# Input tiles 4 to 15 transposed by DMA instead of by TensorE, with new instruction orders

## What was changed

For tiles 4 to 15, `xT` on TensorE and its copy on VectorE are gone. SyncE issues a transposing DMA from `xn` straight into the tile's half of `hT` (`hTd`), and the projections wait for its semaphore; so does the next `xsq`, since it writes over `xn`. Tiles 0 to 3 and the sample tile are transposed as before. All engines' orders are new.

```diff
@@ def tensor @@
 def feat(g, r, bp, full, read):
-    w.wait_ge(v_hT, xo(TILES[r][1]) + 1)
+    if r < 2:
+        w.wait_ge(v_hT, xo(TILES[r][1]) + 1)
+    else:
+        w.wait_ge(d_hT[0], 16 * (r - 1))
+        w.wait_ge(d_hT[1], 16 * (r - 1))
...
 def rows(g, i, full, read):
-    w.wait_ge(v_hT, xo(i) + 1)
+    if i < 4 or i == SI:
+        w.wait_ge(v_hT, xo(i) + 1)
+    else:
+        w.wait_ge(d_hT[i % 2], 16 * (i // 2 - 1))
...
 for r in range(2, NR - 1):
     o_turn(r), mix(s), F(r, 0), scores(a), F(r, 1), scores(b), o_u(a), state(r, 0), ZA(r, 0), onT(s), Q(r, 0), out(s, 0), out(s, 1)
-    Q(r, 1), mix(a), state(r, 1), onT(a), o_u(b), ZA(r, 1), ZB(r, 0), mix(b), out(a, 0), out(a, 1), ZB(r, 1), state(r, 2), onT(b)
-    U(r, 0), xT(n0), U(r, 1), state(r, 3), out(b, 0), V(c), V(d), out(b, 1), I(c), xT(n1), I(d)
+    Q(r, 1), mix(a), state(r, 1), onT(a), ZB(r, 0), o_u(b), ZA(r, 1), out(a, 0), out(a, 1), mix(b), ZB(r, 1), state(r, 2), onT(b)
+    U(r, 0), U(r, 1), V(c), state(r, 3), out(b, 0), V(d), out(b, 1), I(c), I(d)
@@ def scalar @@
 def xsq(i):
-    w.wait_ge(t_xT, x)
+    if i > 4 and i != SI:
+        w.wait_ge(d_hT[(i - 1) % 2], 16 * ((i - 1) // 2 - 1))
+    else:
+        w.wait_ge(t_xT, x)
...
 for r in range(2, NR - 1):
-    osq(s), fsq(z), F(r, 0), fsc(z), s0c(r, 0), s0c(r, 1), F(r, 1), osq(a), oq(r, 0), ln(r), ZA(r, 0), fsq(s), Q(r, 0), Q(r, 1)
-    s0c(r, 2), fsc(s), xsq(n0), oq(r, 1), osq(b), s0c(r, 3), ZB(r, 0), ZA(r, 1), exps(r), ZB(r, 1), oq(r, 2), fsq(a), U(r, 0), U(r, 1)
-    fsc(a), oq(r, 3), xsq(n1), gvv(c), gvv(d), vh(c), vh(d)
+    fsq(z), osq(s), F(r, 0), s0c(r, 0), fsc(z), s0c(r, 1), F(r, 1), osq(a), oq(r, 0), ln(r), ZA(r, 0), fsq(s), Q(r, 0), Q(r, 1), xsq(n0)
+    fsc(s), oq(r, 1), s0c(r, 2), osq(b), ZA(r, 1), ZB(r, 0), exps(r), s0c(r, 3), ZB(r, 1), fsq(a), oq(r, 2), U(r, 0), U(r, 1), fsc(a)
+    gvv(c), oq(r, 3), xsq(n1), gvv(d), vh(c), vh(d)
@@ def vector: the copies xT(n0), xT(n1) leave the order, which is new as well @@
...
@@ def gpsimd @@
 for r in range(2, NR - 1):
-    mixB(s), rpow(s), fpow(z), rpow(a), fpow(s), mixB(a), yg(z), rpow(b), xnn(n0), mixB(b), yg(s), gK(r), fpow(a), gQ(r), yg(a), xnn(n1)
+    rpow(s), fpow(z), mixB(s), rpow(a), fpow(s), mixB(a), yg(z), rpow(b), yg(s), xnn(n0), gK(r), mixB(b), fpow(a), gQ(r), yg(a), xnn(n1)
     vpow(c), vpow(d), gKh(r), gP(r)
@@ def sync @@
+def hTd(i):
+    r, t0 = i // 2, 128 * (i % 2)
+    p = TILES[r - 2][1]
+    for full in (t_F, t_Q, t_ZA, t_ZB, t_U):
+        w.wait_ge(full, p + 1)
+    w.wait_ge(t_V, xo(p) + 1)
+    w.wait_ge(t_I, xo(p) + 1)
+    w.wait_ge(g_xn, 3 * (xo(i) + 1))
+    e.dma_start_transpose(out=hT[r % 2][:, :, t0:t0 + 128], in_=xn[:]).then_inc(d_hT[i % 2], 16)
...
 for r in range(2, NR - 1):
-    xr(s), xl(n0), xl(n1), xr(a), s0x(r, 0), st(z), xr(b), s0x(r, 1), st(s), s0x(r, 2), s0x(r, 3), st(a)
+    xr(s), xl(n0), xr(a), xl(n1), s0x(r, 0), st(z), xr(b), hTd(n0), s0x(r, 1), s0x(r, 2), s0x(r, 3), st(s), hTd(n1), st(a)
```

More of the change, by code:

```diff
@@ L224, in build_nc @@
         a_xsq, g_xn, t_xT, v_hT = (sem(n) for n in ("a_xsq", "g_xn", "t_xT", "v_hT"))
+        d_hT = [sem("d_hT%d" % k) for k in range(2)]
         t_F, t_Q, t_ZA, t_ZB, t_U, t_V, t_I = (sem("t_" + n) for n in ("F", "Q", "ZA", "ZB", "U", "V", "I"))
@@ L491, in I @@
                 rows(G_I, i, t_I, v_I)
[L493 to L496, removed]
+            xT(0), xT(1), F(0, 0), xT(SI), F(0, 1), FS(), Q(0, 0), QS(), prepare(), Q(0, 1), ZA(0, 0), ZA(0, 1), ZAS(), ZB(0, 0), ZB(0, 1), ZBS()
+            U(0, 0), scores_sample(), US(), U(0, 1), V(0), V(1), V(SI), I(0), xT(2), I(1), I(SI), scores(0), xT(3), F(1, 0), F(1, 1), scores(1)
+            o_u(0), state(1, 0), ZA(1, 0), Q(1, 0), mix(0), onT(0), Q(1, 1), o_u(1), state(1, 1), mix(1), ZB(1, 0), ZA(1, 1), out(0, 0), out(0, 1)
+            ZB(1, 1), onT(1), state(1, 2), U(1, 0), U(1, 1), state(1, 3), V(2), out(1, 0), out(1, 1), V(3), I(2), I(3)
             for r in range(2, NR - 1):
@@ L499, in tensor @@
                 o_turn(r), mix(s), F(r, 0), scores(a), F(r, 1), scores(b), o_u(a), state(r, 0), ZA(r, 0), onT(s), Q(r, 0), out(s, 0), out(s, 1)
-                Q(r, 1), mix(a), state(r, 1), onT(a), o_u(b), ZA(r, 1), ZB(r, 0), mix(b), out(a, 0), out(a, 1), ZB(r, 1), state(r, 2), onT(b)
-                U(r, 0), xT(n0), U(r, 1), state(r, 3), out(b, 0), V(c), V(d), out(b, 1), I(c), xT(n1), I(d)
-            scores(12), F(7, 0), o_u(12), F(7, 1), Q(7, 0), scores(13), Q(7, 1), mix(12), onT(12), mix(13), o_u(13), I(14), out(12, 0), out(12, 1)
-            I(15), V(14), onT(13), V(15), out(13, 0), out(13, 1), U(7, 0), U(7, 1), scores(14), ZB(7, 0), o_u(14), scores(15), ZA(7, 0), mix(14)
+                Q(r, 1), mix(a), state(r, 1), onT(a), ZB(r, 0), o_u(b), ZA(r, 1), out(a, 0), out(a, 1), mix(b), ZB(r, 1), state(r, 2), onT(b)
+                U(r, 0), U(r, 1), V(c), state(r, 3), out(b, 0), V(d), out(b, 1), I(c), I(d)
+            scores(12), F(7, 0), o_u(12), F(7, 1), scores(13), Q(7, 0), Q(7, 1), mix(12), onT(12), o_u(13), mix(13), I(14), out(12, 0), out(12, 1)
+            V(14), I(15), onT(13), V(15), U(7, 0), out(13, 0), out(13, 1), scores(14), U(7, 1), ZB(7, 0), o_u(14), scores(15), ZA(7, 0), mix(14)
             ZB(7, 1), o_u(15), ZA(7, 1), onT(14), mix(15), out(14, 0), onT(15), out(14, 1), out(15, 0), out(15, 1)
@@ L697, in bounds @@
                 e.activation(lncol[:, :, 1], lncol[:, :, 0], AF.Tanh, scale=0.5).then_inc(a_lb, 1)
[L699 to L704, removed]
+            xsq(0), cast(0, 0), bounds(), xsq(1), cast(0, 1), xsq(SI), cast(1, 0), F(0, 0), F(0, 1), cast(1, 1), FS(), ln(0), cast(2, 0), cast(2, 1)
+            lnS(), Q(0, 0), QS(), cast(3, 0), cast(3, 1), spatial_bias(), ZA(0, 0), cast(4, 0), ZA(0, 1), Q(0, 1), exps(0), expsS(), ZAS()
+            cast(4, 1), ZBS(), ZB(0, 0), cast(5, 0), cast(5, 1), ZB(0, 1), U(0, 0), cast(6, 0), US(), U(0, 1), gvv(0), cast(6, 1), gvv(1), vh(0)
+            gvv(SI), xsq(2), vh(1), vh(SI), xsq(3), cast(7, 0), cast(7, 1), cast(8, 0), cast(8, 1), s0c(1, 0), F(1, 0), F(1, 1), s0c(1, 1), oq(1, 0)
+            osq(0), ln(1), xsq(4), ZA(1, 0), Q(1, 0), s0c(1, 2), oq(1, 1), Q(1, 1), osq(1), s0c(1, 3), ZB(1, 0), ZA(1, 1), exps(1), ZB(1, 1)
+            oq(1, 2), fsq(0), U(1, 0), fsc(0), U(1, 1), oq(1, 3), xsq(5), gvv(2), gvv(3), vh(2), vh(3)
             for r in range(2, NR - 1):
@@ L707, in scalar @@
                 (n0, n1), s = following(r), SI if r == SQ else None
-                osq(s), fsq(z), F(r, 0), fsc(z), s0c(r, 0), s0c(r, 1), F(r, 1), osq(a), oq(r, 0), ln(r), ZA(r, 0), fsq(s), Q(r, 0), Q(r, 1)
-                s0c(r, 2), fsc(s), xsq(n0), oq(r, 1), osq(b), s0c(r, 3), ZB(r, 0), ZA(r, 1), exps(r), ZB(r, 1), oq(r, 2), fsq(a), U(r, 0), U(r, 1)
-                fsc(a), oq(r, 3), xsq(n1), gvv(c), gvv(d), vh(c), vh(d)
-            fsq(11), fsc(11), F(7, 0), F(7, 1), osq(12), Q(7, 0), Q(7, 1), ln(7), osq(13), exps(7), gvv(14), gvv(15), fsq(12), vh(14), fsc(12)
-            fsq(13), vh(15), U(7, 0), U(7, 1), osq(14), fsc(13), ZB(7, 0), ZB(7, 1), ZA(7, 0), osq(15), ZA(7, 1), fsq(14), fsc(14), fsq(15), fsc(15)
+                fsq(z), osq(s), F(r, 0), s0c(r, 0), fsc(z), s0c(r, 1), F(r, 1), osq(a), oq(r, 0), ln(r), ZA(r, 0), fsq(s), Q(r, 0), Q(r, 1), xsq(n0)
+                fsc(s), oq(r, 1), s0c(r, 2), osq(b), ZA(r, 1), ZB(r, 0), exps(r), s0c(r, 3), ZB(r, 1), fsq(a), oq(r, 2), U(r, 0), U(r, 1), fsc(a)
+                gvv(c), oq(r, 3), xsq(n1), gvv(d), vh(c), vh(d)
+            fsq(11), F(7, 0), F(7, 1), osq(12), Q(7, 0), fsc(11), Q(7, 1), ln(7), osq(13), exps(7), gvv(14), gvv(15), fsq(12), vh(14), fsc(12)
+            U(7, 0), vh(15), fsq(13), U(7, 1), osq(14), fsc(13), ZB(7, 0), ZB(7, 1), ZA(7, 0), osq(15), ZA(7, 1), fsq(14), fsc(14), fsq(15), fsc(15)
         def vector(e):
@@ L755, in xT @@
                     w.wait_ge(t_I, xo(SI) + 1)
-                elif i in (4, 5):
-                    for full in (t_F, t_Q, t_ZA, t_ZB, t_U):
-                        w.wait_ge(full, 2)
                 o = hT[1][:, :, 0:128] if i == SI else hT[i // 2 % 2][:, :, 128 * (i % 2):128 * (i % 2) + 128]
@@ L964, in rf @@
                 e.tensor_scalar(rsf[y % 2][:], ssf[y % 2][:], 1.0 / D, EPS, ALU.mult, ALU.add).then_inc(v_rsf, 1)
[L966 to L971, removed]
+            xT(0), bounds(), cast(0, 0), cast(0, 1), xT(1), cast(1, 0), xT(SI), cast(1, 1), kks(0), kksS(), spatial(), scan(0), cast(2, 0)
+            cast(2, 1), E(0), cast(3, 0), cast(3, 1), scanS(), cast(4, 0), cast(4, 1), cast(5, 0), cast(5, 1), cast(6, 0), bn(0), vr(0), bn(1)
+            scS(), vr(1), bn(SI), cast(6, 1), vr(SI), cast(7, 0), dcs(), I(0), cast(7, 1), vout(SI), cast(8, 0), xT(2), I(1), xT(3), cast(8, 1)
+            khm(1, 0), sc(0), spb(0), sc(1), I(SI), khm(1, 1), kks(1), rs(0), snew(1, 0), onn(0), upd(0), spb(1), khm(1, 2), t1f(0), snew(1, 1)
+            mixA(0), scan(1), khm(1, 3), E(1), rs(1), t1f(1), onn(1), add(0, 0), add(0, 1), mixA(1), snew(1, 2), rf(0), upd(1), snew(1, 3)
```

(31 more changed lines are left out.)

## What the kernel has to compute

```python
def _mixer_layer(x, s0, lb, norm_g, w_in, hgrn_norm_g, sgu_ln_g, sgu_ln_b, w_s, b_s, w_out):
    h = _rms_norm(x, norm_g)
    proj = jnp.einsum('bld,de->ble', h, w_in)          # 1024 -> 3584
    q, f, i, z_a, u, v, z_b = jnp.split(proj, splits, axis=-1)
    qf = silu(q); forget = lbr + (1 - lbr) * sigmoid(f); k = 1 - forget
    o_a, s_new = _hgrn2_chunked(qf, log(forget), k, i, s0)
    o_a = _rms_norm(o_a, hgrn_norm_g) * silu(z_a)
    v_n = _layer_norm(gelu(v), sgu_ln_g, sgu_ln_b)
    o_b = gelu(u) * _chunk_spatial_mix(v_n, w_s, b_s) * silu(z_b)
    out = x + concat([o_a, o_b]) @ w_out
    return out, s_new, v_open
# y = _rms_norm(out, final_norm_g), for the prompt and for the sample
```

## Where the time went without the edit

| what | us |
|---|---|
| median of 3 runs | 409.77 |
| lowest, highest | 406.29, 433.13 |
| the profiled execution's own time | 404.59 |
| its span, slowest of 8 cores (397.5 to 402.7) | 402.7 |

### Its profile

The page is one execution under the profiler, slowest core; times in us unless marked ns, Lnnn a source line. Parts: engine busy times, 40 slices in busy tenths (PEclk is TensorE's granted clock), DMA queues, the critical chain, the costliest instruction groups (busy, mean ns, idle before and its releaser), DMA issues.

```text
span 402.7 us, 9036 instructions; the slowest of 8 cores (397.5 to 402.7 us)
## 1 busy us (share of the span) xinstructions
PE 337.2 (84%) x2824; PEld 239.4 (59%) x2824; DVE 263.6 (65%) x631; ACT 266.2 (66%) x523; POOL 209.9 (52%) x183
## 2 busy tenths in 40 slices
PE   0189979586989889998999899999999999899570
PEld 0167767254864676567656765767658756548430
DVE  0338304585866788578857786878667956896860
ACT  2439498745883699559855986477848874857522
POOL 2220052432566347744685368617991886485725
PEclk9998698896999999999999999999999999999996
DMA  7989999953351636251535143600351302200513
GB/s 197 321 283 261 283 297 296 259 198 113 125 180 30 210 107 184 63 227 55 158 116 199 54 132 106 208 2 33 128 166 45 107 30 77 106 1 2 162 74 130
DMA packets 36913, 57.61 MB, mean 143 GB/s; under 512 B 2946, under 2 KB 20226, under 8 KB 36868
## 3 DMA queue, kind: packets, MB, share of 16 engines
q1 hardware_dynamic: 36868, 57.05, 44.7%
HBM read 43.15 MB, written 13.89 MB: 142 GB/s over the span
## 4 chain that ended last, share of the span: by engine, by line
PE 44%; DVE 17%; issue 13%; ACT 12%; POOL 6%; DMA 5%; POOLq 1%; DVEq 1%; ACTq 0%; SPq 0%
PE bank L308 20%; PE bank L330 9%; PE bank L453 7%; DVE bb L781 3%; DMA sza<-w_in 2%; ACT mixT L680 2%; DMA s0buf<-s 2%; ACT Tt L544 2%; POOL rso L1076 2%; DVE xres L955 1%; DVE vrs L825 1%; DVE mixT L945 1%; DVE t L929 1%; DVE stat L812 1%; PE bank L281 1%
## 5 line engine op out<-in xcount | busy, mean ns | idle before, releaser
L308 PE MATMUL bank<-hT,w_in_sb 128*128 128x256 bf16 x1280 | 155.2, 279 | 7.4 <-ACT Tt L536 3.0
L308 PEld LDWEIGHTS bank<-hT,w_in_sb 128*128 128x128 bf16 x1280 | 126.1, 100 | 27.9 <-issue 9.2
L330 PE MATMUL bank<-w_in_sb,hT 128*128 128x512 bf16 x272 | 64.2, 385 | 5.3 <-DVE w_in_sb L742 4.1
L453 PE MATMUL bank<-w_out_sb,mixT 128*128 128x512 bf16 x272 | 62.8, 379 | 2.3 <-DVE mixT L945 1.9
L1076 POOL TENSOR_TENSOR rso<-rso,mhalf 128x4 f32<-128x4 f32 x17 | 20.8, 1223 | 59.7 <-DVE rso L909 59.7
L330 PEld LDWEIGHTS bank<-w_in_sb,hT 128*128 128x128 bf16 x272 | 26.2, 99 | 36.7 <-issue 8.4
L1091 POOL TENSOR_TENSOR xres<-xres,gf_bc 128x1024 f32<-128x1024 f32 x17 | 44.0, 2586 | 3.2 <-ACT xres L687 3.2
L453 PEld LDWEIGHTS bank<-w_out_sb,mixT 128*128 128x128 bf16 x272 | 25.8, 98 | 32.1 <-issue 3.7
L635 ACT ACTIVATE vhat<-gv,vrs 128x512 bf16<-128x512 f32 x16 | 13.0, 811 | 33.6 <-DVE vrs L825 33.6
L1110 POOL TENSOR_TENSOR mixT<-t,gu 128x512 bf16<-128x512 bf16 x16 | 19.5, 1219 | 22.5 <-DVE t L929 22.1
L955 DVE TENSOR_TENSOR xres<-bank,xres 128x512 f32<-128x512 f32 x34 | 23.1, 687 | 11.1 <-PE bank L453 11.1
(11 more groups left out here) (157 smaller groups left out, 677.4 us busy)
## 6 DMA issues: line engine op xcount, KB each, us to landing
xin<-xp SPq DMA_DIRECT2D x16, 512.0 KB, 6.4
xres<-xp SPq DMA_DIRECT2D x16, 512.0 KB, 4.7
yp<-xres SPq DMA_DIRECT2D x16, 512.0 KB, 3.2
xres<-w_in SPq DMA_DIRECT2D x20, 256.0 KB, 7.4
s0buf<-s SPq DMA_DIRECT2D x16, 256.0 KB, 3.0
ss_o<-s0buf SPq DMA_DIRECT2D x16, 256.0 KB, 2.5
mixT<-w_in SPq DMA_DIRECT2D x8, 256.0 KB, 8.6
s0buf<-w_in SPq DMA_DIRECT2D x5, 256.0 KB, 8.8
```

Source lines behind the costliest of these rows:

```text
L308: mm = e.matmul(banks[bk][:, bl * 256:(bl + 1) * 256], w_in_sb[:, c, col:col + 128], hT[r % 2][:, c, :], start=(c == 0), stop=(c == 7))
L330: mm = e.matmul(banks[bk][:], src[:, c, :], w_in_sb[:, c, 512 * g:512 * g + 512], start=(c == 0), stop=(c == 7))
L453: mm = e.matmul(banks[bk][:], mixT[yo(i) % 2][:, c, :], w_out_sb[:, c, 512 * hf:512 * hf + 512], start=(c == 0), stop=(c == 7))
```

## Forecast, written ahead of the run

TensorE was taken to bound the kernel where the change acts. From 409.8 us, 5.4 us for the transposes and about 1 us for VectorE's copies and freed banks were subtracted: 403.4, predicted 403.5 us, between 395 and 421 us.

## Timing with the edit

Run time went up by 0.87%.

| | before | after |
|---|---|---|
| median of 20 runs each, us | 406.66 | 410.85 |
| ratio to before, 95% interval | 1 | 1.0087 (1.0063 to 1.0111) |
| span of the profiled execution, slowest core, us | 402.7 | 409.0 |
| spans of its 8 cores, us | 397.5 to 402.7 | 399.7 to 409.0 |

The kernel became slower by 0.9%. Some runs fall in a slower state with a lower clock (up to 433 us); medians are over all runs, ratios over the others alone.

The account below looks back on a forecast made before the run.

Parts of the forecast that it names:

- The eight transposes of a tile stand in the chain: In a round's chain of waits on TensorE: 0.45 us per tile, taken away for twelve tiles, 5.4 us saved.
- A transfer that takes 3 to 4 us is just hidden: Second tile of a round: its transposing 256 KB transfer fits the about 4 us left before the next round's projection.
- The strongest way to the other side: Transposing at three times 2.9 us leaves 4.7 us open in six rounds: about 431 us; slower by over 2%: 0.31.
- The new orders count as nothing: New orders bring nothing, since the page shows no idle TensorE in the middle that they could fill.
- 403.5 us, between 395 and 421 us: Whole kernel: predicted time and range, likeliest just inside 2%; chance of within 2% 0.40, faster by over 2% 0.29.

## Looking back

### Why the prediction was wrong

Two costs that the prediction put at nothing add up.

The main cause of the slower time is the place of the second tile's transfer in SyncE's list. SyncE issues every transfer in a fixed order and stops at each wait. Ahead of that transfer stood state stores, and behind each store the reload of the same buffer, which waits until the store has landed. In round 3 the normalised input was ready at 215.11 us and the transfer was issued at 217.66 us; TensorE stood 2.2 us there and 2.9 us a round earlier. With this one step issued ahead of the last store and reload (the early issue below, against the late one of the change) the kernel took 404.3 us instead of 410.9 us, 0.9943 of the kernel before instead of 1.0087, and these two waits were gone on all eight cores. With the first and last rounds put back to their old orders the same move took it from 406.9 to 401.4 us.

The second cause is the new orders of the first rounds and the last. With the old ones put back there (the old ends below) the kernel took 406.9 us instead of 410.9 us, 0.9993 of the kernel before; with the transfer issued early as well, 401.4 us instead of 404.3 us.

Point by point:

- *The eight transposes of a tile stand in the chain, 0.45 us a tile, 5.4 us in all.* Borne out, but not measured by itself. With the transfer issued early rounds 2 to 5 took 161.6 us instead of 166.6 us (medians of the eight cores): 5.0 us for eight tiles, of which the transposes are 3.6 us by the rows of before. The new orders have a share in the 5.0 us: with all orders old and the transfer issued early it was 164.6 us. There rounds 2 and 3 became 1.7 us shorter each, for 0.9 us of transposes, and round 5 became 1.8 us longer.
- *A transfer that takes 3 to 4 us is just hidden, since about 4 us stay between the normalisation and the next round.* Here the prediction failed. The size was right: 3.1 us from issue to landing. But it set the transfer's start to the end of the normalisation, and never asked what SyncE does at that moment. The start was 2.55 us later, set by the landing of a store (4.2 us) that has nothing to do with the input. The order of SyncE stood in the diff, and which of its steps wait for a landing stood in the code. The prediction also read the time that stays in one round, round 3, and took it for all six. In round 5 the trace of before shows less: the input was normalised at 296.10 + 1.12 = 297.22 us and the next round's first projection began at 299.53 us, 2.3 us and not the 4.8 us of round 3 (the rows are below the list). At this place TensorE waits 1.5 to 1.7 us for the transfer on all eight cores with the change, and with the early issue still 1.5 us.
- *The strongest way to the other side is a slow transfer of 6 to 9 us.* Wrong rival. At a median of 3.1 us the transfer landed little later than plain ones of 256 KB (2.5 and 3.1 us in the same stretch). The Trainium skill, page "VectorE: DVE Perf Modes", section "The three transpose paths", gives 1309 ns for a DMA transpose of one 128x128 block in bf16; eight of them one after another would be 10.5 us, an estimate from that page. This case's trace shows 3.1 us for eight blocks in one transfer, so the measurement decides, and the figure can't be added up by blocks.
- *The new orders count as nothing, since there is no idle TensorE to fill.* Wrong, in both directions. At both ends they cost 0.9% with the late issue (1.0087 against 0.9993) and 0.8% with the early one (0.9943 against 0.9862). In the middle rounds, with early issue, they gain about as much: with all orders old 0.9938, with the middle ones new 0.9862. With the late issue that gain is within the noise (1.0021 against 0.9993). All new orders, but the transposes on TensorE, gave 1.0197.
- *403.5 us, between 395 and 421 us.* The ratio that it stood for was 403.5 / 409.8 = 0.985. The kernel with old ends, new middle rounds and early issue reached 0.986, but that this is so near is luck: new orders in the middle, counted as nothing, brought 0.8 points of it, and transfers with early issue in the old orders brought only 0.6. The measured 410.9 us lies inside the range, on the side that it kept for a slow transfer, and the transfer was not slow.

The rows on round 5, timeline of the kernel before:

```profile
296.10 1.12 POOL L1009 TENSOR_SCALAR xn<-xin,rsx 128x1024 bf16<-128x1024 f32 x1 [0.17 <-DVE vrs L820]
...
299.53 1.91 PE L308 MATMUL bank<-hT,w_in_sb 128*128 128x256 bf16 x16
```

How the two causes share depends on the core. What is held waits for the landing of stores, and this differs from core to core: rounds 2 to 5 took 162.9 to 167.9 us with the late issue, 161.1 to 161.7 us with the early one. The metric is the slowest core. On the median core (its span, mean of the runs that the ratios rest on) the orders at the ends cost more than the held transfer: 403.8 us with the change, 400.1 us with the early issue, 399.1 us with the old ends, 395.2 us with both, and 401.0 us before.

What stays open: which step of the new first rounds costs its share. In their round 1 TensorE waits for VectorE's addition into `xres`, 1.1 to 3.7 us on each core, with late and early issue alike; with the old first rounds no core shows this wait. But that step wasn't tried alone. The part from round 6 on took 102.1 to 102.7 us on the slowest core of every kernel with transfers and 100.6 us before. Most of that goes with a lower clock at the end (the last section); what makes the clock fall is open.

### What to carry to other kernels

When a step moves from an engine to a DMA, its start moves into the list of the engine that issues it: read that list as a schedule, and look for waits on other transfers' landings ahead of the new one. A reload that waits for its buffer's store to land holds everything behind it; put an issue with a deadline ahead of such a pair. Read the time that a transfer may take in every round, not in one. Orders laid out for a change should be timed apart from it, since here, with the early issue, they gained in the middle rounds what they lost at the ends.

### What the runs showed of the hardware

A transposing transfer keeps SyncE longer than a plain one: 1.22 us for its issue, against 0.37 us for a reload and 0.46 us for a state store in the same rows of round 3. It also moves in smaller packets: twelve transfers added 49,586 - 36,913 = 12,673 packets and 3.15 MB, about 250 bytes each.

VectorE's scan got longer where GpSimd's multiplication of a whole tile had started first. After, round 3 (timeline, GpSimd and VectorE):

```profile
193.74 2.35 POOL L1098 TENSOR_TENSOR xres<-xres,gf_bc 128x1024 f32<-128x1024 f32 x1
194.21 4.03 DVE L789 TENSOR_TENSOR_SCAN bb<-reset,Tt 128x1024 f32<-128x1024 bf16 x1
```

The same pair in the kernel before:

```profile
188.92 2.36 POOL L1091 TENSOR_TENSOR xres<-xres,gf_bc 128x1024 f32<-128x1024 f32 x1
191.35 2.28 DVE L781 TENSOR_TENSOR_SCAN bb<-reset,Tt 128x1024 f32<-128x1024 bf16 x1
```

The multiplication ended at 193.74 + 2.35 = 196.09 us, and 2.28 us later is 198.37 us; the scan ended at 198.24 us. It looks as if it waited for the other's end and then took its usual time. The Trainium skill, page "SBUF — State Buffer", section "SBUF: two separate sides", states that VectorE and GpSimd share a pair of ports which the one that starts first holds for its whole instruction, for a VectorE operation with two inputs in SBUF when the GpSimd one reads SBUF; these rows agree. With the transfer issued early the scan of round 3 still took 3.8 to 4.0 us on all eight cores, and rounds 2 to 5 took 161.1 to 161.7 us. So it is not what that move removed; what it costs by itself was not tried.

TensorE's granted clock near the end: in the kernel after, sixteen matmuls of the last ZA took 3.02 us behind 4.06 us of idle time, before 1.91 us behind 2.90 us. TensorE's timelines, after and then before:

```profile
383.95 0.24 PE L385 MATMUL bank<-Spb,Qt 128*128 128x128 bf16 x1 [4.06 <-DVE on L924]
...
385.15 3.02 PE L313 MATMUL bank<-hT,w_in_sb 128*128 128x256 bf16 x16
```

```profile
379.28 0.22 PE L377 MATMUL bank<-Spb,Qt 128*128 128x128 bf16 x1 [2.90 <-DVE on L916]
...
379.94 1.91 PE L308 MATMUL bank<-hT,w_in_sb 128*128 128x256 bf16 x16
```

The granted clock was 0.57 from 384 to 388 us after and 1.00 from 379 to 382 us before: it had fallen from 2.4 to 1.2 GHz for most of these matmuls. The same sixteen took 1.91 us on all eight cores of the kernel before and 3.0 to 3.6 us on all eight of the kernel after. The length of the idle time alone doesn't decide it: in the kernel with old orders and transfers, behind 2.8 to 2.9 us of idle time on every core, two cores took 1.91 us and six took 3.1 to 3.6 us.

What it costs shows in the kernel with the old orders at both ends and the late issue. There one core took 1.91 us for the sixteen, and from round 6 on 101.1 us; the seven others took 2.8 to 3.5 us and 102.3 to 102.8 us. The kernel before took 100.6 to 100.7 us on its eight cores. So some 1.5 us of the 2 us that the kernels with transfers lose there go with the lower clock, an estimate from these rows.
